# Values one place later in the load queue of a decoder step's attention

**Profile.** The page is one execution under the profiler, slowest core; times in us unless marked ns, Lnnn a source line. Parts: engine busy times, 40 slices in busy tenths (PEclk is TensorE's granted clock), DMA queues, the critical chain, the costliest instruction groups (busy, mean ns, idle before and its releaser), DMA issues.

```text
span 1588.7 us, 32022 instructions
## 1 busy us (share of the span) xinstructions
PE 1465.2 (92%) x11959; PEld 1266.3 (80%) x11959; DVE 944.9 (59%) x1819; ACT 611.1 (38%) x1163; POOL 288.4 (18%) x302
## 2 busy tenths in 40 slices
PE   4899999999998999979999888878879999999996
PEld 2688899999996777756666555647779999999995
DVE  0422473699656444445556556646699963799654
ACT  2512531354415221245455455443355431344323
POOL 0100230455100200010000000000047610545000
PEclk8899999999998999989999999988989999999998
DMA  9995232333222233468999989972212322333221
GB/s 332 390 331 180 54 88 84 109 87 100 68 79 81 79 97 110 136 194 253 305 311 301 274 293 307 289 230 67 67 54 87 100 69 79 113 87 95 73 73 60
DMA packets 224740, 245.75 MB, mean 155 GB/s; under 512 B 11679, under 2 KB 155673, under 8 KB 224610
## 3 DMA queue, kind: packets, MB, share of 16 engines
q1 hardware_dynamic: 224610, 244.03, 49.1%
HBM read 236.91 MB, written 7.08 MB: 154 GB/s over the span
## 4 chain that ended last, share of the span: by engine, by line
PE 69%; SPq 9%; DVE 8%; DMA 5%; issue 5%; ACT 3%; POOL 0%; ACTq 0%; DVEq 0%
PE ps L1007 36%; PE ps L1576 10%; PE ps L310 9%; SPq L1773 3%; SPq L1793 3%; DMA wada<-in_w_ada_dram 2%; DVE ring_lo L999 2%; PE ps L1880 2%; PE ps L1350 2%; PE ps L294 2%; PE ps L1892 2%; SPq L1785 1%; PE ps L1933 1%; DMA k_ring<-in_cache_win_k_dram 1%; DMA ring_raw<-in_ffn_w_in_dram 1%
## 5 line engine op out<-in xcount | busy, mean ns | idle before, releaser
L999 DVE TENSOR_TENSOR ring_lo<-ring_raw,ring_hi 128x512 fp32r<-128x512 f32 (+1 forms) x302 | 273.3, 938 | 46.8 <-ACT ring_hi L985 38.5
L985 ACT ACTIVATE ring_hi<-ring_raw 128x512 fp32r<-128x512 f32 (+1 forms) x337 | 190.4, 610 | 201.5 <-DMA ring_raw<-in_ffn_w_out_dram 175.9
L1007 PE MATMUL ps<-f2hi,ring_hi 128*128 128x288 f32 x704 | 208.7, 296 | 0.0
L1007 PE MATMUL ps<-f2lo,ring_hi 128*128 128x288 f32 x704 | 207.7, 295 | 0.0
L1007 PE MATMUL ps<-f2hi,ring_lo 128*128 128x288 f32 x704 | 207.0, 294 | 0.0
L1007 PE MATMUL ps<-hhi,ring_hi 128*128 128x288 f32 x572 | 171.3, 299 | 8.4 <-DVE hlo L414 5.4
L1007 PE MATMUL ps<-hlo,ring_hi 128*128 128x288 f32 x572 | 169.2, 296 | 0.0
L1880 PEld LDWEIGHTS ps<-ident,k_ring 128*128 128x128 f32 x832 | 94.3, 144 | 63.9 <-issue 44.2
L285 DVE TENSOR_TENSOR wlo<-w,whi 128x1024 fp32r<-128x1024 f32 x50 | 62.2, 1248 | 136.3 <-ACT whi L279 136.0
L1880 PE MATMUL ps<-ident,k_ring 128*128 128x128 f32 x832 | 120.2, 283 | 21.7 <-DMA k_ring<-in_cache_diff_k_dram 8.3
L1007 PEld LDWEIGHTS ps<-f2hi,ring_lo 128*128 128x128 f32 x704 | 132.6, 188 | 0.0
(11 more groups left out here) (264 smaller groups left out, 3137.7 us busy)
## 6 DMA issues: line engine op xcount, KB each, us to landing
wada<-in_w_ada_dram SPq DMA_DIRECT2D x18, 2048.0 KB, 13.1
ring_raw<-in_ffn_w_in_dram SPq DMA_DIRECT2D x140, 256.0 KB, 3.1
k_ring<-in_cache_diff_k_dram SPq DMA_DIRECT2D x128, 256.0 KB, 3.6
v_ring<-in_cache_diff_v_dram SPq DMA_DIRECT2D x128, 256.0 KB, 5.0
ring_raw<-in_ffn_w_out_dram SPq DMA_DIRECT2D x64, 256.0 KB, 2.8
w<-in_w_qkv_dram SPq DMA_DIRECT2D x24, 512.0 KB, 3.8
k_ring<-in_cache_win_k_dram SPq DMA_DIRECT2D x48, 256.0 KB, 7.2
v_ring<-in_cache_win_v_dram SPq DMA_DIRECT2D x48, 256.0 KB, 5.2
```

Source lines behind the costliest of these rows:

```text
L985: eng.activation(hi_of(g, i)[:, 0:n, :], raw_of(g, i)[:, 0:n, :], ACT.Copy).then_inc(sem("g_hi"), 1)
L999: eng.tensor_tensor(lo_of(g, i)[:, 0:n, :], raw_of(g, i)[:, 0:n, :], hi_of(g, i)[:, 0:n, :].bitcast(F32), ALU.subtract).then_inc(sem("g_lo ...
L1007: m = nc.tensor.matmul(ps[:, bank, 0:TH], w, x, start=(first and n == 0), stop=(last and n == 2), skip_group_check=True)
```

**Timings so far.**

| | before |
|---|---|
| time, median of 3 | 1590.21 us (1586.72 to 1591.46) |
| the profiled execution's own time | 1590.76 us |
| its span | 1588.7 us |
| PE, DVE, ACT, POOL busy | 92%, 59%, 38%, 18% |
| loads of paged keys, paged values | 128 each of 256 KB, landing after 3.6 and 5.0 us |
| loads of window keys, window values | 48 each, landing after 7.2 and 5.2 us |
| chain that ended last: queue of SyncE | 9% of the span |

**Computes.**

```python
# mixer A: 8 heads x 64, dilated windows over win_k / win_v (2048 cached positions)
for window, dil in ((128, 1), (512, 4), (2048, 16)):
    o, lse = dilated_gather_attention(aq, kcat, vcat, dil, window // dil)
    outs.append(o); lses.append(lse)
a_out = merge_by_denominator(outs, lses)
# mixer B: differential attention over a paged cache, 16 pages of 128 positions
past_k = pool_k[page_table].reshape(b, PAST_LEN, B_HEADS, 2, HEAD_DIM)
past_v = pool_v[page_table].reshape(b, PAST_LEN, B_HEADS, B_VDIM)
a = softmax(where(mask, s, -inf))          # s: scores of bq against past and new keys
attn = a[:, :, 0] - lam * a[:, :, 1]
b_out = diff_head_norm(einsum('bhqk,bkhe->bqhe', attn, v_all), subln_g, lam_init)
```

**Change tried.** The loop over quarters `i` of sequence `b` in the load queue issues the keys of quarter (b, i), then the values of the quarter LAG = 5 places back. It now issues the values of the quarter 6 places back. Where TensorE uses the values is unchanged (5 steps back), and so are the gates. The six passes of the loop after the last sequence still reach its last quarter of values.

```diff
@@ -1808,7 +1808,7 @@ def attend_sync(load): for i in quarters(b):
-                    vb, vi = back(b, i, LAG)
+                    vb, vi = back(b, i, LAG + 1)
                     if alive(vb):
                         load(vb, vi, 1)
```

**Estimate beforehand.** The prediction took the nearly full SyncE load queue to pace attention as much as TensorE. It summed +2.2 us for the moved stall and at most +2.1 us at the start to about +3.8 us: 1594 us, range 1587 to 1602.

**Outcome.** The kernel now needs 1.4% more time.

The changed kernel takes 1611.11 us (1605.25 to 1616.46, 4 runs) against 1589.39 us (1586.72 to 1591.46, 4 runs): a ratio of 1.0141, 95% interval 1.0118 to 1.0163. It is 22 us slower; the prediction was 1594 us, at most 1602. (Four runs of the kernel before are counted here, so its median differs from the 1590.21 us of three.)

The account below looks back on a forecast made before the run.

Parts of the forecast that it names:

- The queue is nearly full, and paces the kernel: In attention, the one SyncE queue issuing every load was said to pace the kernel as much as TensorE does.
- The stall moves from keys to values: Around 885 us in attention, TensorE's 3.56 us stall on keys was to become a stall on values, landing at 898.0.
- The stall grows by 2.2 us: In attention, values would land at 898.0 us where TensorE used them at 895.80, adding 2.2 us.
- This is an offset paid once, not once per sequence: While the queue is full, the 2.2 us is paid once and carried into later sequences, which TensorE and VectorE pace.
- At the start the first values are pushed behind a gate, 2.1 us at most: At the start, first values stand behind keys waiting for a ring slot, adding at most 2.1 us.
- In the later sequences values keep a slack of over a step, so nothing is added: In later sequences, values were to arrive over one step before use, adding nothing.
- The other side: 6.5 us of waits for value slots come back: Strongest opposing case: two queue waits for value slots, 6.5 us, vanish if the queue is full there; kernel at 1583.7 us.

**Why the prediction was wrong.**

The main cause first. The values of quarter 0 of each sequence (V0, window values) are issued behind the keys of quarter 6 (K6, paged keys), and land so late that TensorE turns K6 late. This turning frees the ring slots for the second quarter of window keys of the next sequence (K1), and the SyncE queue, in program order, stands before K1 once per sequence (3.9, 5.8 and 6.1 us in three sequences) with all later loads behind it. With the values of this one quarter late and all others in their old place the kernel took 1613.24 us against 1589.39 us, with the whole change 1611.11 us.

- *The queue is nearly full, and paces the kernel.* Right. With the page numbers fixed in the program, so that the queue reads none into registers (and other pages are loaded), the changed order took 1576.5 and the order before 1576.9 us: the difference between them vanished with the queue's load.
- *The stall moves from keys to values.* Right: TensorE's products no longer waited for keys (8.3 us before for paged ones), and waits for values came to 30.8 us.
- *The stall grows by 2.2 us.* The direction was right, the size too small: V0 was used 3.9 us later than before in the second sequence. TensorE waited twice there, 3.17 us for the last paged values of the sequence before and 1.89 us for V0, where it had waited once, 1.88 us for keys.
- *This is an offset paid once, not once per sequence.* This step failed, and with it the sum. It took the queue as a stream that always runs, because in the rows it hardly waited. At one gate it had only 1.4 us to spare: TensorE ended the turning of K6 at 765.3, the queue came to K1 at 766.7. Once TensorE was later by more than that, late values led to late turning, a closed gate and late loads, and these to late values in the next sequence. K1 left the queue every 51.4 us in place of 45.3, with 5.8 us of standing. The prediction checked the gate of the paged keys behind a stall ("opened steps earlier") and not that of the window keys three quarters on.
- *At the start the first values are pushed behind a gate, 2.1 us at most.* They were pushed by much more, from 697.37 to 705.31, and it cost TensorE nothing: it used them at 712.78 in place of 712.59, and all work around them had moved by the same 0.2 us. The term should have been 0.
- *In the later sequences values keep a slack of over a step, so nothing is added.* The slack was not there: TensorE still waits 2.64 and 2.85 us for values that it uses at 956 and 964 us. The size of the term was nearly right all the same, and by luck: V0 of the fifth sequence was used 20.2 us late, and the stage ended 21.2 us late.
- *The other side: 6.5 us of waits for value slots come back.* Rightly held for idle time of late sequences. All of it lay after 900 us, and 6.9 us are there after the change too.
- The lower clock was not foreseen. It adds 1.6 us to the delay in the second sequence, where it followed TensorE's waits for values; how much of the 22 us is due to it was not tested apart.

The Trainium skill ("DMA: Bandwidth & Descriptors", Issuing engines are not separate DMA queues) says that issuing from several engines only saves the sequencer's time, which is usually small beside the transfer. Here the queue's time was not small: four pages of keys took 4.1 us of it (2.2 us to read the page numbers, 1.9 us for the four issues), and a page landed 3.6 us after its issue (median).

**What to carry to other kernels.**

When one in-order queue issues loads for several rings, list its gates and for each the spare time between "gate opens" and "queue arrives". A delay larger than the smallest spare time need not be paid once: it can come back every round, since the consumer that is late also opens the gate late. Here it did so in every sequence when the values of quarter 0 were late, and for three sequences when only those of quarter 7 were (1599.09 us). Swapping two neighbours in such a queue can be no small change when they are needed in the old order; and before changing the order of a full queue, look for work in it that is no load at all, here 17.6 us of register reads per sequence.

**What the runs showed of the hardware.**

- Reading a page number into a register of the SyncE queue and preparing it took 0.55 us (0.26 load, 0.15 arithmetic, the rest gaps); with the reads taken out, and other pages read, the kernel before took 12.1 us less (1588.96 to 1576.85 us), the changed one 34.6 us less (1611.11 to 1576.47 us).
- Issuing a transfer of 256 KB took the SyncE queue 0.47 us for a page (1.88 us for four) and 0.61 us for a strided window tile (1.84 us for three).
- TensorE dropped to 1.2 GHz for 3 to 4 us after waits of 3.17 and 1.89 us that ended 7.3 us apart, with a granted clock of 0.50 from 764 to 766 us. In the kernel before, a single wait of 1.88 us, ended at 754.95, was followed by 1.00 (755 to 764 us), and a single one of 3.56 us, ended at 891.04, by 0.58 and 0.57 (892 to 896 us).
